# Making the 32-sample-row tile of a projection whole at the filler point that enters it

## The diff under test

When TensorE is asked to fill up to a chunk that lies in a strip tile (the 32 sample rows of a 512-column job), it goes on to that tile's last chunk. The points behind it then find those chunks done and begin where the tile ended. ScalarE's and the other engines' points are as before.

```diff
         def fill_to(who, eng, upto):
 
             if who == "pe":
+                k = max(i for i in range(len(table)) if starts[i] < max(upto, 1))
+                if in_strips(k):
+                    upto = starts[k + 1]
                 for x in range(done["pe"], upto):
                     k = max(i for i in range(len(table)) if starts[i] <= x)
                     product(eng, k, x - starts[k])
```

## What the kernel has to compute

```python
h = rmsnorm(x, lp['norm1'])
(a_q, a_k, a_v, a_iq, a_ik, a_iw, r_q, r_k, r_v, r_g,
 c_q, c_f, c_i, c_g, m_z, m_xbc, m_dt, gates) = jnp.split(h @ lp['w_in'], SPLIT_POINTS, axis=-1)
...
branches = jnp.stack([o_a, o_b, o_c, o_d], axis=2).astype(dtype)
up = jnp.einsum('btnw,nwd->btnd', branches, lp['w_branch'])
g = jax.nn.sigmoid(gates.reshape(B, T, N_BRANCH, D_MODEL).astype(F32))
merged = jnp.sum(g * up.astype(F32), axis=2).astype(dtype)
x = x + merged @ lp['w_out']
ff_gate, ff_up = jnp.split(rmsnorm(x, lp['norm2']) @ lp['w_gu'], 2, axis=-1)
x = x + (jax.nn.silu(ff_gate) * ff_up) @ lp['w_down']
```

## Baseline

| | before |
|---|---|
| median of three runs | 3439.85 us (3438.88 to 3441.38) |
| span of the profiled execution (its own time) | 3443.1 us |
| TensorE matmul busy (PE) | 3247.8 us, 94% |
| VectorE, ScalarE, GpSimd busy | 51%, 23%, 20% |
| mean granted TensorE clock | 0.980 of full speed |

### One profiled run, no edit

How to read it: one execution, slowest core, us unless ns; L and a number is a source line. 1 busy time by engine, 2 the same in 40 slices (tenths; PEclk the granted TensorE clock), 3 DMA queues, 4 the chain that set the end, 5 groups by cost and what they waited for, 6 DMA issues and landing times. The chain is left out here.

```text
span 3443.1 us, 45110 instructions
## 1 busy us (share of the span) xinstructions
PE 3247.8 (94%) x17766; PEld 2278.4 (66%) x17766; DVE 1766.2 (51%) x3094; ACT 786.2 (23%) x1716; POOL 679.8 (20%) x680
## 2 busy tenths in 40 slices
PE   5999899999999999999989989999999999999998
PEld 2644555577677778888846445455866776888886
DVE  3247398134634456665412664960445534666743
ACT  1133323123323211000012233231233232101001
POOL 0010221301221243332001004113012222333400
PEclk9999999999999999999999999999999999999999
DMA  4222255533323132222223214547242331323222
GB/s 151 76 91 78 81 194 194 192 118 129 93 66 127 41 126 74 87 85 74 86 85 114 75 47 164 172 133 269 84 127 66 105 99 53 111 74 98 68 71 97
DMA packets 273746, 368.16 MB, mean 107 GB/s; under 512 B 36878, under 2 KB 168974, under 8 KB 273396
## 3 DMA queue, kind: packets, MB, share of 16 engines
q1 hardware_dynamic: 230156, 262.38, 23.3%
q0 software_dynamic: 21504, 75.51, 6.6%
q10 hardware_dynamic: 21864, 27.28, 2.2%
HBM read 314.82 MB, written 50.31 MB: 106 GB/s over the span
## 5 line engine op out<-in xcount | busy, mean ns | idle before, releaser
L451 PE MATMUL ps<-hT,ring 128*128 128x272 f32 x3072 | 784.9, 407 | 28.5 <-ACT xT L504 10.3
L451 PEld LDWEIGHTS ps<-hT,ring 128*128 128x128 f32 x3072 | 583.7, 196 | 187.6 <-issue 48.3
L445 PE MATMUL ps<-ring,hT 128*128 128x512 f32 (+2 forms) x1440 | 613.4, 569 | 26.1 <-ACT stage L530 14.7
L445 PEld LDWEIGHTS ps<-ring,hT 128*128 128x128 f32 (+1 forms) x1440 | 248.1, 190 | 290.0 <-issue 248.5
L2663 PE MATMUL ps<-hT,ring 128*128 128x272 f32 x1136 | 275.7, 393 | 0.0
L451 PE MATMUL ps<-branchT,ring 128*128 128x272 f32 x1024 | 246.4, 395 | 9.8 <-ACT arena L499 5.0
L2663 PEld LDWEIGHTS ps<-hT,ring 128*128 128x128 f32 x1136 | 216.0, 190 | 44.3
L451 PEld LDWEIGHTS ps<-branchT,ring 128*128 128x128 f32 x1024 | 191.0, 190 | 59.0 <-ACT arena L499 10.7
L2663 PE MATMUL ps<-arena,ring 128*128 128x272 f32 x720 | 172.7, 393 | 0.5 <-issue 0.5
L2663 PEld LDWEIGHTS ps<-arena,ring 128*128 128x128 f32 x720 | 136.8, 190 | 29.2 <-issue 1.3
L1046 DVE MAX8 branchT<-arena 32x8 f32<-32x2080 f32 x64 | 148.2, 2316 | 2.2
(11 more groups left out here) (497 smaller groups left out, 4712.0 us busy)
## 6 DMA issues: line engine op xcount, KB each, us to landing
ring<-in_w_in SPq DMA_DIRECT2D x45, 2048.0 KB, 8.4
ring<-in_w_gu SPq DMA_DIRECT2D x44, 1024.0 KB, 6.4
spill<-stage ACTq DMA_DIRECT2D x72, 256.0 KB
arena<-spill SPq DMA_DIRECT2D x16, 1024.0 KB, 5.5
ring<-in_w_branch SPq DMA_DIRECT2D x16, 1024.0 KB, 5.0
ring<-in_w_down SPq DMA_DIRECT2D x8, 1536.0 KB, 6.5
ring<-in_w_down SPq DMA_DIRECT2D x8, 1280.0 KB, 5.8
ring<-in_w_out SPq DMA_DIRECT2D x4, 2048.0 KB, 10.5
```

The lines of the kernel that those rows point to most:

```text
L445: mm = pe.matmul(bank[0:m, 0:w], hT[:, c, t0:t0 + m], slot3(j)[:, c, 0:w], start=(c == 0), stop=(c == kn - 1))
L451: mm = pe.matmul(bank[:, 0:HALF], slot3(j)[:, c, at:at + P], src, start=(c == 0), stop=(c == kn - 1))
```

## Timing with the edit

New time over old: 1.0018, so close to no change.

The kernel became slower: 3447.72 us (median of 21 runs, 3441.95 to 3457.40) against 3439.88 us (median of 21 runs of the kernel before), ratio 1.0018 with a 95% interval of 1.0011 to 1.0025, that is 3.8 to 8.6 us. (Each ratio here is an estimate with its own interval, not the quotient of the two medians beside it.) The predicted 3435.3 us lay on the other side, and the range up to 3440.0 us did not hold the time.

What follows compares the result with a forecast made beforehand. TensorE, busy 94% of the span, was taken to set the pace. Savings of 0.4 us (`r0`), 1.1 (`r3`) and 0.8 (sample stage) made 2.3 us a layer, 4.6 in all, to 3435.3 us, range 3431.0 to 3440.0.

Steps and rivals of the forecast that it cites:

- a joined tile is busy 1.95 us: Each sample-row tile made in one go: busy 1.95 us; if all become so, 3.3 us a layer of busy time saved.
- the joined tile of `r0`: Among the query and key transposes: half of 0.83 us counted, 0.4 us a layer, as transposes may wait for ScalarE.
- the joined tile of `r3`: In the attention's last head pairs: 1.1 of 1.73 us a layer counted as saved, since TensorE also waits for ScalarE.
- the sample stage: At the tiles of `c3`, `z` and `c1`: the saved busy time is kept whole, 0.8 us a layer.
- 0.15 us put down for `z`: In the sample stage, between `r1` and `c1`: joining the tile of `z` saves about 0.15 us a layer.
- strongest adverse case: In attention and `r0`: delayed exponentials and waiting transposes; nothing saved, 2 us a layer added, 3443 us, still within 0.2%.
- later stages are TensorE's own: Behind the joined tiles: later stages are paced by TensorE and carry a saving to the end; no separate size given.

## Afterwards

### Why the prediction was wrong

The main cause: in the stage that scores the samples' cached keys, the pieces of the sample-row tiles were cover. Joining them lengthened that stage from 212.95 us (mean of four layers in two kernels without the join there) to 214.88 us (mean of six layers in three traces of two kernels with it), 1.9 us in each layer and 3.9 us in both. The sample-row tiles of three jobs, `c3`, `z` and `c1`, are made there, among the transposes that turn pages of cached keys. At each of these six tiles of both layers TensorE fell back by 0.65 to 0.7 us. At the tile of `c3` the wait for the bank of the next job's first tile grew from 0.75 to 1.32 us, and 0.34 us of waiting for ScalarE's copies of the turned keys came in new; at `z` and `c1` the wait for the bank grew by 0.79 us each. With these three tiles alone joined, the stage took 214.80 and 215.23 us; with all others joined and these left in pieces, 212.70 and 212.99 us. When ScalarE was allowed to empty the finished bank one of its points earlier, the kernel took 3422.64 us with the pieces and 3423.97 us with these tiles joined (four runs each, a difference within their spread), and by the traces the same joins brought TensorE forward by 0.75 us per layer instead: the price was the hand-off, not the joined matmuls.

Point by point:

- The prediction took it that a joined tile is busy 1.95 us. That was right: the windows of the kernel after show 1.95 or 1.96 us for every tile looked at, where the cut ones showed up to 0.90 + 2.78 = 3.68. About 0.3 us of these 3.68 were not the cut but the clock: two of the eight pieces fell into a stretch at half clock and took 0.48 and 0.65 us instead of 0.42 to 0.43. The Trainium skill's page "TensorEngine Tiling (Array Packing)", section "Tiling Modes", says that a change of the tiling mode drains the engine; the trace agrees so far as a tile cut into five stretches among full-array transposes was busy 2.78 us and in one stretch 1.95 us. What part of the difference is such a drain, no row separates.
- The prediction gave the joined tile of `r0`, made among the transposes of queries and keys, a gain of 0.4 us per layer: half of its busy time saved, as the transposes behind it would wait for ScalarE. It was right in size and not shown in its reason. The stretch of its transposes went from 19.68 to 19.38 us in one layer and 19.18 us in the other. But the transposes behind the joined tile show no wait, and the wait ahead of the next job's tile was 0.26 us after and 0.29 us before. From the tile's first matmul to that job's first it took 4.81 instead of 5.32 us; the part that the first layer lost again lies in front of the attention's first logits.
- The prediction gave the joined tile of `r3`, made in the attention's last query block, a gain of 1.1 us per layer. That failed. From the start of the instruction that writes the attention's last mask to the first matmul of the sample stage, traces with 10.2 us at half clock took 41.84 to 41.91 us without the join (six layers) and 42.02 to 42.06 us with it (four layers); with 13.7 us at half clock, 43.45 us without (two layers) and 43.66 and 43.72 us with it. So the join costs 0.1 to 0.3 us: what it saves in busy time lay in the shadow of the waits for ScalarE and VectorE. Behind the joined tile waits come back. One group of transposes waited 0.44 us for VectorE's normalised probabilities before:

```profile
374.67 0.63 PE L936 MATMUL ps<-cst,arena 128*128 128x128 f32 x4 [0.44 <-DVE arena L1035]
```

and one waits 1.59 us after:

```profile
367.65 1.95 PE L442 MATMUL ps<-ring,hT 128*32 128x128 f32 x64 [2.60 <-ACT stage L530]
...
375.21 0.63 PE L939 MATMUL ps<-cst,arena 128*128 128x128 f32 x4 [1.59 <-DVE arena L1038]
```

- The prediction let the sample stage, with the tiles of `c3`, `z` and `c1`, keep all of the busy time saved, 0.8 us per layer. This was the step that failed most: the stage lost 1.9 us. Its busy time of matmuls was read as time on the path, since TensorE was busy most of that stage (198.6 of the 210 us from 395 to 605 us). But the wait ahead of the next tile, on ScalarE, ended last there (0.75, 0.53 and 1.02 us behind the three tiles), and the pieces of filler in front of these waits were free. The prediction used that very argument for `r3` and not for `c3`, `z` and `c1`. (The 0.15 us put down for `z` was a size off too: its cut tile was busy 2.16 us, so 0.21 us were saved.) Of the about 8 us between the 4.6 us forecast as saved and the 3.5 us lost that the stages add up to, about 5.4 us lie in this term and 2.6 us in that of `r3`.
- The prediction's strongest adverse case was that nothing is saved and 2 us a layer are added, to 3443 us, still within 0.2%. The slowdown of 0.18% (0.11 to 0.25%) is near that bound by luck: the time was 4.7 us above the 3443, and the case put the waits into the attention and `r0`, not into the key stage.
- The prediction took it that later stages are TensorE's own and pass on what comes before them. That held for the first layer's feed-forward part with the projections behind it, which stayed at 611.2 to 611.5 us in all traces.

What stays open: the stages add up to less than the time first measured. Two layers give +3.9 us in the key stage, -0.8 us in `r0` and +0.4 us behind the attention's last mask, 3.5 us in all, against 3.8 to 8.6 us measured at first and 2.1 to 8.3 us (0.06 to 0.24%) in the second measurement of the same kernel. The interval of the second holds the sum; of the first, at least 0.3 us lies in no stage compared at equal time at half clock. At the same time at half clock (20.5 us), the softmax and value stage behind the keys took 122.45 to 122.97 us with the join in the key stage and 122.81 to 123.66 us without it (three layers each, no early emptying). These ranges overlap, so that this stage gives back 0.6 us per layer, the difference of the means, is not shown. The time at half clock differs widely between layers of the same code (10 to 24 us in the stage of the HGRN mixer). In the second measurement the granted clock was as high with the change as without it (0.9802 and 0.9800, means over 11 and 15 runs), so more time at half clock does not show as a cause there; for the first it was not settled.

### What to carry to other kernels

Filler that stands between an engine's product and its wait for the next free buffer is paid for by that wait; here its own cost was nothing, and making it compact moved the idle time into the open. Before filler is made denser, look at every point that loses its piece and ask what ends the wait behind it. If the wait is for another engine that empties a buffer late in its program order, moving that release can be worth more: here it shortened the kernel by 0.6%, where the busy time that the join removes, 6.7 us by the windows of the kernel before, would have been 0.2% at best.

### What was not expected of the hardware

The stretches at half of TensorE's clock fall in different places in executions of the same code. From the attention's first logits to the start of the instruction that writes the mask of its fourth query block, a layer took 159.3 us with none and 161.9 to 162.1 us with 6.8 us of them, and both kinds occur in the kernel before as in the one with `r0` and `r3` joined. This alone is a step of 2.7 us, more than the 1.9 us that the join cost the key stage, and it makes the comparison of single traces misleading unless stages are compared at the same time at half clock.
